# A prologue with its modulation, filters and token transposes interleaved, and a new order of attention steps, in a four-layer diffusion trunk on eight cores

**Profile.** The page is one execution under the profiler, slowest core; times in us unless marked ns, Lnnn a source line. Parts: engine busy times, 40 slices in busy tenths (PEclk is TensorE's granted clock), DMA queues, the critical chain, the costliest instruction groups (busy, mean ns, idle before and its releaser), DMA issues.

```text
span 4169.0 us, 51586 instructions; the slowest of 8 cores (4117.8 to 4169.0 us)
## 1 busy us (share of the span) xinstructions
PE 3314.5 (80%) x18244; PEld 1510.0 (36%) x18244; DVE 1898.0 (46%) x3379; ACT 1378.5 (33%) x2220; POOL 217.2 (5%) x267
## 2 busy tenths in 40 slices
PE   1588796677999887879995577799965578787998
PEld 0133343444444342234442222244433333333443
DVE  0244045546335423253365532433575555555337
ACT  0233535554212444641224457431232120104120
POOL 1000000000010000000000000000001100000000
PEclk8566898889999999999998789899977789898999
DMA  9302423102863502146632020275435634344321
GB/s 179 110 30 79 103 66 38 21 1 37 137 99 63 127 16 64 61 89 98 92 54 49 1 32 1 34 119 77 66 78 95 126 94 130 104 124 81 59 43 61
DMA packets 232912, 306.12 MB, mean 73 GB/s; under 512 B 16466, under 2 KB 201203, under 8 KB 232404
## 3 DMA queue, kind: packets, MB, share of 16 engines
q0 software_dynamic: 182000, 220.15, 31.3%
q1 hardware_dynamic: 50660, 82.67, 6.2%
HBM read 449.97 MB, written 32.57 MB: 116 GB/s over the span
## 4 chain that ended last, share of the span: by engine, by line
PE 60%; DMA 11%; DVE 10%; ACT 9%; issue 8%; DVEq 0%; SPq 0%; ACTq 0%; POOL 0%; POOLq 0%
PE psall L527 16%; PE psall L491 15%; PE psall L1653 5%; ACT PT L1975 4%; PE psall L477 3%; PE psall L1237 3%; PE psall L956 3%; PE psall L1700 3%; DMA ring<-ada_w 2%; PE psall L971 2%; DMA ring<-hy_w_in 2%; PE psall L1755 2%; PE psall L1764 2%; DMA Ht<-Hscr 2%; PE psall L1781 1%
## 5 line engine op out<-in xcount | busy, mean ns | idle before, releaser
L491 PE MATMUL psall<-hT,ring 128*128 128x512 bf16 x3072 | 684.1, 385 | 39.4 <-DVE x L725 13.2
L527 PE MATMUL psall<-ring,uT 128*128 128x512 bf16 x3072 | 666.8, 379 | 0.0
L1975 ACT ACTIVATE PT<-psall 128x1024 bf16<-128x1024 f32 (+1 forms) x480 | 472.2, 1008 | 264.4 <-PE psall L1700 195.6
L621 ACT ACTIVATE r<-psall 128x512 f32<-128x512 f32 x384 | 228.9, 596 | 753.3 <-PE psall L491 749.2
L491 PEld LDWEIGHTS psall<-hT,ring 128*128 128x128 bf16 x3072 | 301.7, 99 | 411.1 <-issue 65.3
L527 PEld LDWEIGHTS psall<-ring,uT 128*128 128x128 bf16 x3072 | 299.2, 98 | 360.2 <-issue 2.6
L717 DVE TENSOR_TENSOR psall<-psall,gate_bc 128x512 f32<-128x512 f32 x288 | 197.9, 696 | 476.6 <-PE psall L527 273.6
L828 DVE TENSOR_TENSOR uT<-r 128x512 bf16<-128x512 f32 x320 | 221.7, 693 | 384.5 <-ACT r L621 384.5
L1653 PE MATMUL psall<-ring,hT 128*128 128x512 bf16 x1440 | 359.5, 403 | 34.3 <-DMA ring<-na_w_qkv 11.6
L1764 PE MATMUL psall<-PT,V 128*64 128x512 bf16 (+1 forms) x704 | 131.3, 388 | 112.0 <-ACT PT L1975 66.4
L581 ACT ACTIVATE lnmv<-lnmv 128x2 f32<-128x2 f32 x48 | 10.0, 208 | 634.6 <-DVE lnmv L757 634.6
(11 more groups left out here) (189 smaller groups left out, 3631.1 us busy)
## 6 DMA issues: line engine op xcount, KB each, us to landing
ring<-mlp_w POOLq DMA_DIRECT2D x64, 1024.0 KB, 14.0
ring<-ada_w POOLq DMA_DIRECT2D x48, 1024.0 KB, 17.8
ring<-hy_w_in POOLq DMA_DIRECT2D x18, 1024.0 KB, 11.5
ring<-Cm POOLq DMA_DIRECT2D x12, 1024.0 KB, 8.1
ring<-Sm POOLq DMA_DIRECT2D x12, 1024.0 KB, 7.6
tab<-tabs_scr SPq DMA_DIRECT2D x32, 384.0 KB
Ht<-Hscr SPq DMA_DIRECT2D x96, 128.0 KB
Hscr<-hst SPq DMA_DIRECT2D x80, 128.0 KB
```

The costliest lines, as they stand in the source:

```text
L491: m = pe.matmul(k.ps[:, b, :], lhsT=slot[:, kc, mb * 128:(mb + 1) * 128], rhs=k.hT[:, kc, tb * 512:(tb + 1) * 512], start=(kc == 0), stop= ...
L527: m = pe.matmul(k.ps[:, b, :], lhsT=k.uT[:, 8 * r + kc, t * 128:(t + 1) * 128], rhs=slot[:, kc, :], start=(r == 0 and kc == 0), stop=(r == ...
L621: act.activation(k.r32[:, r % 2, :], k.ps[:, b, :], AF.Relu).then_inc(*k.act_did.up("r1", i, r))
L1975: act.activation(a.PT[:, n % 4, :, 0:width], k.ps[:, b:b + 2, 0:width], AF.Exp, scale=0.125).then_inc(*k.act_did.up("P", i, blk, n))
```

**Starting point.**

| what | us |
|---|---|
| median of 3 runs (lowest, highest) | 4266.24 (4160.24, 4468.39) |
| profiled execution, device time | 4170.03 |
| profiled execution, span of the slowest core (core 3) | 4169.0 |
| spans of all cores | 4117.8 to 4169.0 |
| TensorE busy | 3314.5 (80%) |
| VectorE busy | 1898.0 (46%) |
| ScalarE busy | 1378.5 (33%) |
| mean granted TensorE clock, core 3 | 0.889 |

**Reference program.**

```python
for i in range(4):                       # mixers: differential, neighbourhood, grouped-query attention, Hyena
    mod = silu(c or c_ctx) @ ada_w[i] + ada_b[i]            # six parts of 1024 per token group
    h = x * (1 + mod[1]) + mod[0]
    o = mixer_i(h)                                          # softmax attention with w_o, or Hyena
    x = layer_norm(DN_ALPHA * x + mod[2] * o, ln_g[i, 0], ln_b[i, 0])
    h = x * (1 + mod[4]) + mod[3]
    x = layer_norm(DN_ALPHA * x + mod[5] * (relu(h @ w1) ** 2 @ w2), ln_g[i, 1], ln_b[i, 1])

def hyena_filters_fft(L, ...):           # needed in layer 3 only, made from weights alone
    hid = sin(freq * (emb @ w1 + b1)); hid = sin(freq * (hid @ w2 + b2))
    window = exp(-exp(log_decay) * t[:, None])
    filt = ((hid @ w3) * window).reshape(L, 2, 2, 1024)
    fwd, bwd = filt[:, :, 0], filt[:, :, 1]
    return rfft(concat([fwd, 0, reversed bwd]))             # L = 256 and L = 1024
```

**Modification.**

- The 12 modulation pieces of layer 0 no longer stand ahead of the filters: one follows the taps of each of the two orders, and one the spectra, in each of the four parts (two lengths, two halves of the channels).
- The small loads that the filters need are issued first; the token loads (6 MB) follow the first filter weights. The filter weights `w3s` have two sets of buffers.
- The filter network is computed on 128 rows, twice the same 64; the two taps matmuls of a pair (forward and backward) read rows 0 to 63 and rows 64 to 127.
- The tokens' copies to bf16 and transposes are placed among the spectra of length 1024.
- In the attention cores the scores and the exponential of step n + 2 precede the values of step n; the sums follow later, output projections are cut into halves of four matmuls at fixed steps, and statistics, normalization and the updates of `x` are items of their own, spread over later steps.

```diff
 def pe_start(k):
-    for j in range(12):
-        pe_ada(k, 0, j, MIX_SLOTS)
     pe_filters(k)
-    for p in range(6):
-        pe_hT(k, 0, p, 0)
-        pe_hT(k, 0, p, 1)
...
+def filter_ada(Ln, dblk, place):
+    return (0 if Ln == 256 else 6) + 3 * dblk + place
+def first_tokens(Ln, dblk, fch):
+    return dblk * 4 + fch // 2 if Ln == 1024 and fch % 2 == 1 else None
...
-                        pe.matmul(k.ps[:, b, :], lhsT=f.h2T[:, tch * 128:(tch + 1) * 128], rhs=f.w3s[:, j, :],
+                        rows = slice(64 * j, 64 * j + 64)
+                        pe.matmul(k.ps[:, b, :], lhsT=f.h2T[rows, tch * 128:(tch + 1) * 128], rhs=f.w3s[rows, o, :],
                                   start=True, stop=True).then_inc(...)
+                pe_ada(k, 0, filter_ada(Ln, dblk, o), MIX_SLOTS)
...
+                    p = first_tokens(Ln, dblk, fch)
+                    if p is not None and 1 <= p <= 6:
+                        pe_hT(k, 0, p - 1, 0)
+                        pe_hT(k, 0, p - 1, 1)
...
+            pe_ada(k, 0, filter_ada(Ln, dblk, 2), MIX_SLOTS)
...
 def sp_start(k):
     sp_load(k, k.cvec[:], d["cvec"], "cvec")
-    sp_load(k, k.lngc[:], d["lng_col"], "lngc")
-    sp_load(k, k.lnbcol[:], d["lnb_col"], "lnbcol")
+    sp_load(k, f.w1s[:], d["hy_w1"], "hw1")
+    sp_load(k, f.embT[:, 0:256], d["embT256"], "embT", 256)
...
     sp_ada_cols(k, 0)
-    for t in range(NT):
-        sp_load(k, k.x[:, t, :], d["xin"][t * 128:(t + 1) * 128, :], "x", t)
...
-                    if k.w3_user is not None:
-                        pLn, pd, po = k.w3_user
+                    if len(users) >= 2:
+                        pLn, pd, po = users[-2]
                         sp.wait_ge(*k.pe_did.at("taps", pLn, pd, po, pLn // 128 - 1, j))
...
 def core_order(kind, blk):
-        items = [("values", blk, n)]
-        lag = 0 if blk == "C" else 1
-        if kind != "da" and n >= lag:
-            items.append(("sums", blk, n - lag))
-        if n + 2 < len(steps):
-            items += [("scores", blk, n + 2), ("exp", blk, n + 2)]
+        items = [("scores", blk, n + 2), ("exp", blk, n + 2)] if n + 2 < len(steps) else []
+        items.append(("values", blk, n))
+        if kind != "da":
+            upto = n + 1 if blk == "C" or n == len(steps) - 1 else n - (n > 0 and steps[n - 1][3])
+            for m in range(summed, upto):
+                items.append(("sums", blk, m))
+                if steps[m][4]:
+                    items.append(("divide", blk, steps[m][0]))
+            summed = max(summed, upto)
...
+def out_fill(kind, i, tiles, turn_rest):        # da, per tile n at step s = 10 * n + 10
+            put(s + 2, ("out", t, 0, 0))
+            put(s + 3, ("out", t, 0, 1), ("out", t, 1, 0))
+            put(s + 4, ("out", t, 1, 1), ("add", t, 0))
+            put(s + 5, ("add", t, 1))
+            put(s + 8, ("bn", hs, t // 2, t % 2))
+            ...
+    gap = 3 if kind == "na" else 4              # na and gq
+    s = 3
+    for t in tiles:
+        for h in range(2):
+            put(s, ("out", t, h, 0))
+            put(s + 1, ("out", t, h, 1))
+            put(s + 2, ("add", t, h))
+            s += gap
+        ...
```

More of the change, by code:

```diff
@@ L308, in buffers @@
     f.embT = sbuf(k, "embT", [33, 1024], F32)
[L309 to L316, removed]
+    f.w1s = sbuf(k, "hw1", [33, 128], F32)
+    f.w2s = sbuf(k, "hw2", [64, 128], F32)
+    f.w3s = sbuf(k, "hw3", [128, 2, 512], F32)
+    f.cols = sbuf(k, "hcols", [128, 4], F32)
+    f.fb = sbuf(k, "hfb", [128, 2], F32)
+    f.h1T = sbuf(k, "h1T", [128, 1024], F32)
+    f.h2T = sbuf(k, "h2T", [128, 1024], F32)
+    f.ktmp = sbuf(k, "ktmp", [128, 512], F32)
     f.ldec = sbuf(k, "ldec", [128, 2, 512], F32)
@@ L466, in pe_hT, with pe_out @@
     m.then_inc(*k.pe_did.up("hT", hs, p, half))
-def pe_out(k, key, t, h, lhs, w, banks=ALL7):
+def pe_out(k, key, t, h, lhs, w, banks=ALL7, parts=(0, 1)):
     pe = k.pe
     slot = slot_view(k, w)
[L473 to L476, removed]
+    if 0 in parts:
+        k.banks.take(banks, "o", key, t, h)
+        pe.wait_ge(*free_bank(k, "o", key, t, h))
+        pe.wait_ge(*landed(k, w))
+    b = k.banks.of("o", key, t, h)
+    for kc in range(4 * parts[0], 4 * parts[-1] + 4):
         m = pe.matmul(k.ps[:, b, :], lhsT=lhs(kc), rhs=slot[:, kc, :], start=(kc == 0), stop=(kc == 7))
@@ L735, in vec_add, with vec_bn @@
             vec_xa(k, key, t, h)
[L738 removed]
+def vec_bn(k, hs, p, tt, key):
     vec = k.vec
@@ L749, in vec_stats, with vec_var @@
     for h in range(2):
-        for tt in range(2):
-            vec.wait_ge(*k.vec_did.at("xa", key, 2 * p + tt, h))
-            vec.bn_stats(k.lnst[:, 2 * (q % 2) + tt, h, :], k.x[:, 2 * p + tt, h * 512:(h + 1) * 512]).then_inc(*k.vec_did.up("bn", hs, p, tt, h))
+        vec.wait_ge(*k.vec_did.at("xa", key, 2 * p + tt, h))
+        vec.bn_stats(k.lnst[:, 2 * (q % 2) + tt, h, :], k.x[:, 2 * p + tt, h * 512:(h + 1) * 512]).then_inc(*k.vec_did.up("bn", hs, p, tt, h))
+def vec_var(k, hs, p):
+    vec = k.vec
+    q = pair_of(hs, p)
+    mv = mv_view(k, hs, p)
     for tt in range(2):
@@ L757, in vec_stats @@
     vec.tensor_scalar_add(mv[:, :, 2:3], mv[:, :, 1:2], LN_EPS).then_inc(*k.vec_did.up("var", hs, p))
+def vec_stats(k, hs, p, key):
+    for tt in range(2):
+        vec_bn(k, hs, p, tt, key)
+    vec_var(k, hs, p)
 def vec_nmr(k, hs, p):
@@ L787, in vec_x, with vec_xb @@
     vec.wait_ge(*loaded(k, "lnbc0", i, j))
-    vec.wait_ge(*loaded(k, "lnbc", i, j))
+    xt = k.x[:, 2 * p + tt, :]
+    vec.scalar_tensor_tensor(xt, xt, mv[:, tt, 0:1], k.lnbc[:, 0, :], ALU.subtract, ALU.mult).then_inc(*k.vec_did.up("xc", hs, p, tt))
+def vec_xb(k, hs, p, tt, i, j):
+    vec = k.vec
+    mv = mv_view(k, hs, p)
+    vec.wait_ge(*loaded(k, "lnbc", i, j))
+    xt = k.x[:, 2 * p + tt, :]
+    vec.wait_ge(*k.vec_did.at("xc", hs, p, tt))
+    vec.scalar_tensor_tensor(xt, xt, mv[:, tt, 2:3], k.lnbc[:, 1, :], ALU.mult, ALU.add).then_inc(*k.vec_did.up("x", hs, p))
+    k.vec_did.also("xt", hs, 2 * p + tt)
+def vec_x(k, hs, p, i, j):
     for tt in range(2):
-        xt = k.x[:, 2 * p + tt, :]
-        vec.scalar_tensor_tensor(xt, xt, mv[:, tt, 0:1], k.lnbc[:, 0, :], ALU.subtract, ALU.mult).then_inc(*k.vec_did.up("xc", hs, p, tt))
+        vec_xc(k, hs, p, tt, i, j)
     for tt in range(2):
[L793 to L796, removed]
+        vec_xb(k, hs, p, tt, i, j)
 def vec_hT(k, hs, p, half):
@@ L941, in pe_filters @@
                     pe.wait_ge(*loaded(k, "embT", Ln))
-                    m = pe.matmul(k.ps[0:64, b, 0:n], lhsT=f.w1s[0:33, :], rhs=f.embT[0:33, n0:n0 + n], start=True, stop=True)
+                    m = pe.matmul(k.ps[:, b, 0:n], lhsT=f.w1s[0:33, :], rhs=f.embT[0:33, n0:n0 + n], start=True, stop=True)
                 else:
@@ L945, in pe_filters @@
                     pe.wait_ge(*k.act_did.at("sin", Ln, 0, n0))
-                    m = pe.matmul(k.ps[0:64, b, 0:n], lhsT=f.w2s[0:64, :], rhs=f.h1T[0:64, n0:n0 + n], start=True, stop=True)
+                    m = pe.matmul(k.ps[:, b, 0:n], lhsT=f.w2s[0:64, :], rhs=f.h1T[0:64, n0:n0 + n], start=True, stop=True)
                 m.then_inc(*k.pe_did.up("fh", Ln, j, n0))
@@ L984, in act_start, with act_first_tokens @@
     act_filters(k)
-    for p in range(6):
+def act_first_tokens(k, p):
+    act = k.act
+    if p < 6:
         if p >= 2:
@@ L991, in act_start @@
             act.activation(xn[:, tt, :], k.x[:, 2 * p + tt, :], AF.Copy).then_inc(*k.act_did.up("xnb", 0, p))
[L992 to L996, removed]
+    if p >= 1:
+        act_hT(k, 0, p - 1, 0)
+        act_hT(k, 0, p - 1, 1)
 def act_filters(k):
@@ L1044, in act_filters @@
                         spec_n += 1
+                p = first_tokens(Ln, dblk, fch)
+                if p is not None and p <= 6:
+                    act_first_tokens(k, p)
 def vec_start(k):
-    for j in range(12):
-        vec_ada(k, 0, j)
     vec_filters(k)
@@ L1100, in sp_start @@
     sp_load(k, k.cvec[:], d["cvec"], "cvec")
-    sp_load(k, k.lngc[:], d["lng_col"], "lngc")
-    sp_load(k, k.lnbcol[:], d["lnb_col"], "lnbcol")
-    sp_ada_cols(k, 0)
-    for t in range(NT):
-        sp_load(k, k.x[:, t, :], d["xin"][t * 128:(t + 1) * 128, :], "x", t)
[L1106 to L1111, removed]
+    sp_load(k, f.w1s[:], d["hy_w1"], "hw1")
+    sp_load(k, f.embT[:, 0:256], d["embT256"], "embT", 256)
+    sp_load(k, f.cols[:, 0:3], d["hy_cols"], "hcols")
+    sp_load(k, f.w2s[:], d["hy_w2"], "hw2")
+    sp_load(k, f.tcol[:, 0:2], d["tcol256"], "tcol", 256)
+    sp_ada_cols(k, 0)
     n = 0
+    users = []
     for Ln in (256, 1024):
@@ L1124, in sp_start @@
                 for j, c0 in enumerate((cF, cF + 1024)):
-                    if k.w3_user is not None:
-                        pLn, pd, po = k.w3_user
+                    if len(users) >= 2:
+                        pLn, pd, po = users[-2]
                         sp.wait_ge(*k.pe_did.at("taps", pLn, pd, po, pLn // 128 - 1, j))
```

(103 more changed lines are left out.)

29 lines of the change are left out of this document (15 added, 14 removed).

**Forecast.** The prologue was taken as a chain of stages with different limits, attention as TensorE and ScalarE waiting for each other and VectorE. 4170 - 120 - 60 = 3990 us, raised for moving stalls to 4015 us, range 3930 to 4130.

**Effect.** Faster: a run takes 4.5% less time than it did.

The changed kernel takes 3970.15 us in the median of 4 runs (3958.3 to 4342.29) against 4213.24 us (4148.01 to 4468.39) before; the ratio is 0.9548, with an interval of 0.9484 to 0.9611. In some executions of most kernels here the cores of one die ran at a lower granted clock; ratios leave these out, and stage lengths are read on undisturbed cores. The profiled execution took 3963.63 us, span 3962.6 us on core 2, mean clock 0.903.

The account below looks back on a forecast made before the run.

Parts of the forecast that it names:

- 120 us from the prologue: Prologue: first and last stage put under the middle one, plus faster taps and a second filter-weight buffer; about 120 us gained.
- 60 us from the attention layers: Three attention windows, 810 us: about a third of TensorE's idle time won back, 60 us, not counting a better clock.
- the 25 us that it kept back for stalls that move: Whole kernel: stalls tend to move rather than vanish, so the sum of 3990 us was raised to 4015 us.
- the 4170 us of one execution: Whole kernel before the change: the 4170 us from which the forecast subtracted its gains.
- Modulation under the filters: First 117 us of the prologue, paced by transfers: laid under the middle stage, 80 us gained.
- The 10 us for competing transfers: Prologue: 10 us added for modulation and token transfers that now compete with the short filters.
- the way to the other side: Queued filter loads and stores give back 90 us; later layer-norm items outweigh attention's gain by 40; about 4180 us; slower 0.02.
- Taps on two halves of the rows: Prologue taps: a pair takes 1.73 instead of 3.46 us, then VectorE binds at 2.79; four stretches gain 21 us.
- The second buffer of filter weights: Prologue filters: a second buffer for their weights saves perhaps 10 us of load waits.
- Transposes under the spectra: Last 25 us of the prologue: transposes take TensorE's time among the spectra, 10 us gained.
- TensorE's 212 us of idle time in three windows: Attention windows, 810 us with TensorE busy for 598: about a third of this idle time was to be won back.
- two means: Attention: scores ahead of values, and halved projections, together should win back 60 us.

**Why the prediction was right, and where its steps missed.**

The prediction put the changed kernel at 4015 us with a range of 3930 to 4130 and a chance of 0.87 for faster by over 2%. It took 3970.15 us; the ratio to the kernel before is 0.9548, which is 188 us of that kernel's 4154.6 us. The sum behind the forecast was 120 us from the prologue and 60 us from the attention layers, 180 us in all. The stages of the prologue do overlap, and TensorE and ScalarE do wait for each other less, but both sizes missed, in opposite directions: the new prologue alone was worth 80 us and the new attention order alone 109 us. That their sum came within 8 us of the measured change is luck; the range was wide enough for either error by itself. The forecast lies 45 us above the measured time mainly through the 25 us that it kept back for stalls that move, and through its start from the 4170 us of one execution, 15 us over 4154.6.

**The main cause** is two independent gains. With the new prologue alone the kernel took 4071.81 and 4076.93 us, 0.9806 of the kernel before, about 80 us; with the new attention order alone it took 4044.44 and 4045.83 us, a ratio of 0.974, about 109 us. The product of the two ratios is 0.955, the ratio of the whole change. So attention gave more than half, where a third had been forecast.

**Prologue: 120 us forecast, 106 us gained at the first projection, 87 us at the first score.** Its steps, by what the runs measured:

- Modulation under the filters was put at 80 us: the 117 us of the stage less 15 for first loads, 10 for competing transfers and 12 for modulation matmuls. With modulation and token loads ahead of the filters again the first projection came at 444.8 instead of 392.9 us, so the overlap is worth 52 us. The 10 us for competing transfers was the mis-sized term. The short filters, from their first matmul to the first one of length 1024, took 83.4 us with modulation and tokens loaded ahead of them and 130.8 us beside these transfers, 47 us more (the matmuls of six modulation pieces, some 11 us of TensorE, are in it). The one queue of small transfers shows how: one store of a spectrum took 15.8 us, the loads of filter weights stood behind the stores, and TensorE waited 29.2 us for those of the second half of the channels, where it had waited 13.1 us before. So the way to the other side that the prediction described, small loads and stores held up in one queue, was real in part.
- Taps on two halves of the rows were put at 21 us, and that step held: with both matmuls of a pair on rows 0 to 63 the first projection came 21.6 us later. At a granted clock of 0.50 three pairs took 5.10 us on the two halves, 1.70 us each, and eight pairs 27.65 us on the same rows, 3.46 us each; VectorE then sets the pace with 2.79 us. The Trainium skill, "TensorE: Matmul & The Clock Gate", section "Part 3: Packing small matmuls — row/col tiling", says that matmuls on distinct row groups run concurrently; the trace agrees, in float32 too, with 1.70 us for both.
- The second buffer of filter weights was to save 10 us of load waits. No saving shows: TensorE's waits for filter weights went from 32.9 us to 82.9 us (medians over the cores), and were 55.0 us with modulation and tokens out of the way. Part of the rise is the faster taps, which come to the wait sooner: with taps on the same rows again it was 66.4 us.
- Transposes under the spectra were put at 10 us. What is left of the gain is 106.3 - 51.9 - 21.6 = 32.8 us for them, the second buffer and the earlier small loads; they were not taken apart. But the closing stage of transposes had also covered the last stores: before, the first projection came 27.6 us after the last spectrum store was issued; now this store is issued 5.7 us after the first projection (the medians of the two times).
- The handing over to the first layer was left out of the sum. The first layer's load of its lambda parameters stood behind the last spectrum stores and the last gate row in the one queue, and landed 85 us earlier, not 106: 19 us were given back there, between the first projection and the first score (117.3 us before, 136.2 after). The gate row is the small part: with the gate rows loaded at the start these were still 131.2 us.

**Attention: 60 us forecast, about 109 us measured.** The reading was right that TensorE and ScalarE wait for each other: in blocks A and B of the third attention layer TensorE was busy for 74% before and 86% after, and the layer went from 371.8 to 320.5 us. The step that failed is the size. Of TensorE's 212 us of idle time in three windows 60 were to be won back; in blocks A and B of the three layers it went from 211 to 131 us, 80 us less, and the layers together are 93 us shorter. The stretches outside the layers, which the sum put at nothing, gave some 20 us more. The forecast named two means, scores ahead of the values and halved projections. Neither is the cause by itself. These parts were put back or moved one at a time in the changed kernel (layers in us):

| changed alone | first layer | second | third | sum |
|---|---|---|---|---|
| nothing (kernel after) | 351.2 | 274.2 | 320.5 | 945.9 |
| scores behind values | 368.9 | 261.6 | 331.2 | 961.7 |
| layer norm together, a step behind | 368.1 | 276.8 | 320.7 | 965.6 |
| layer norm in the step of the projection | 344.4 | 263.7 | 320.7 | 928.8 |
| whole projections | 349.5 | 279.0 | 316.3 | 944.8 |
| sums not put off | 353.3 | 275.9 | 317.9 | 947.1 |
| all (kernel before) | 376.3 | 290.8 | 371.8 | 1038.9 |

None gives back more than 20 of the 93 us. So the gain of the third layer, 51 us, belongs to the order as a whole; it is shown for the list of items taken together (with the new attention order alone this layer took 319.2 us), and not for any one of them. What the traces show of it is the turn-taking before. In the third layer, timeline before, around one norm:

```profile
2583.84 0.21 ACT L581 ACTIVATE lnmv<-lnmv 128x2 f32<-128x2 f32 x1 [5.34 <-DVE lnmv L757]
2584.14 0.21 ACT L583 ACTIVATE lnmv<-lnmv 128x2 f32<-128x2 f32 x1
2584.25 1.92 ACT L1975 ACTIVATE PT<-psall 128x1024 bf16<-128x1024 f32 x2
...
2585.41 0.64 PE L1764 MATMUL psall<-PT,V 128*64 128x512 bf16 x2 [4.48 <-ACT PT L1975]
...
2586.40 0.61 PE L1700 MATMUL psall<-hT,kT 64*128 64x512 bf16 x2
```

ScalarE stands 5.34 us for the variance with two exponentials behind it in its queue, TensorE then stands 4.48 us for the exponential, and its pairs take 0.61 to 0.64 us, at a granted clock of 0.50 from 2585.3 to 2590 us, instead of the 0.39 to 0.41 us at 1.00 before the norm. A theory made from this, that the in-order wait for the variance (26 us in each layer) was the main cost, fell: with that item back in the projection's step ScalarE's waits were 20 us in each layer again and no layer was longer. With the rest of the new order ScalarE's standing is covered by work that TensorE has; in that run TensorE was busy for 189 of 225 us in the third layer. Which of the old pieces together cost the 51 us is open. Kernels with two parts undone at once would tell; they were not tried. Nor were two pieces put back at all: the steps at which projections stand (every fourth now and every fifth before, in the third layer) and the transposes of the finished tiles, now apart from the projections.

The stretches that hold the MLPs and the last layer, whose code the change leaves alone except for the last projections of each attention layer, gave another 24 us (13.7 between the layers, 10.2 after them). With the attention order alone they are shorter by 24.5 us together, with the prologue alone by 5.4 us, so it comes with the attention order, and a few us of it are likely those by which the profiled execution of the kernel before was slower than its others. Why code that is the same ran shorter stays open.

**What to carry to other kernels.**

When stages with different limits are laid over each other, sum the transfers of all of them and look at the smallest one that a chain waits for: here stores of 128 KB slowed down beside the loads of modulation and tokens, the filter weights stood behind them in the same queue, and the short filters took 47 us more; a small load of the next stage in that queue cost 19 us. When engines in program order take turns at standing still, one wait in the profile is no price: removing it moves the wait, and putting it back may cost nothing. Undo parts in pairs as well as singly before naming one as the cause. And compare the times of two instructions only at the same granted clock.

**What the runs showed of the hardware that was not expected.**

- At a granted clock of 0.50, float32 matmuls of 64 rows by 512 columns on different halves of the rows took 1.70 us for two, where two on the same rows took 3.46 us; the gain in the kernel stopped at VectorE's 2.79 us.
- A store of 128 KB took 1.7 us in quiet stretches and, in the longest case on the chain, 15.8 us beside the loads of modulation and tokens.
- The same move can have either sign within one kernel: scores ahead of values gained 18 us in the first attention layer and cost 13 us in the second.
- ScalarE's idle time ahead of its variance operation, 0.3 us after and 19.3 us with the item moved close, changed the third layer by 0.2 us.
